# Output weights of the cross-attention loaded behind query weight slabs 17 to 19 instead of behind slab 16

### Which function is being tuned?

```python
mix = _hybrid_mixer(x, w_in[l], b_fox_f[l], lb_table[l], hgrn_norm_g[l], w_out[l])
x = _layer_norm(ALPHA * x + mix, ln1_g[l], ln1_b[l])
xa = _memory_cross_attention(x, mem, xa_wq[l], xa_wkv[l], xa_wo[l])
x = _layer_norm(ALPHA * x + xa, ln2_g[l], ln2_b[l])
ff = _conv_ffn(x, ffn_w_up[l], ffn_conv_w[l], ffn_conv_b[l], ffn_w_down[l])
x = _layer_norm(ALPHA * x + ff, ln3_g[l], ln3_b[l])

def _memory_cross_attention(x, mem, wq, wkv, wo):
    q = _heads(jnp.einsum('bsd,dc->bsc', x, wq), XATTN_HEADS, XATTN_HEAD_DIM)
    kv = jnp.einsum('bmd,dc->bmc', mem, wkv)
    k, v = jnp.split(kv, 2, axis=-1)
    ...
    logits = jnp.einsum('bhqd,bhmd->bhqm', q, k).astype(jnp.float32) / math.sqrt(XATTN_HEAD_DIM)
    p = jax.nn.softmax(logits, axis=-1)
    o = jnp.einsum('bhqm,bhmd->bhqd', p.astype(v.dtype), v)
    return jnp.einsum('bsc,cd->bsd', _merge(o), wo)
```

### What was edited?

In GpSimd's program the wait for the last matmul of the mixer's output projection and the load behind it stand after the issue of slab 19, and no longer after that of slab 16.

```diff
                 for n in range(24):
                     if n >= 4:
                         wait_slab_used(e, n - 4)
                     e.dma_start(out=WU[n % 4][:].rearrange("p c n -> p (c n)"), in_=wslab[n]).then_inc(*slab_in[n % 4](n))
-                    if n == 16:
+                    if n == 19:
                         e.wait_ge(*y_ps.past(0, NT - 1, 1))
                         e.dma_start(out=W[:].rearrange("p c n -> p (c n)"), in_=woP).then_inc(*wo_in())
```

### What does the profiler show before the change?

One profiled execution on the slowest core, in us unless ns is written; L12 is line 12 of the kernel. 1 busy time (PEld: TensorE's weight loads), 2 busy tenths in 40 slices (PEclk: granted clock), 3 DMA queues, 4 the chain that ended last, 5 costly groups with the idle time before them and its releaser, 6 DMA issues.

```text
span 1458.9 us, 34290 instructions; the slowest of 8 cores (1440.7 to 1458.9 us)
## 1 busy us (share of the span) xinstructions
PE 1359.0 (93%) x10837; PEld 773.7 (53%) x10837; DVE 898.1 (62%) x1771; ACT 926.4 (63%) x1601; POOL 327.1 (22%) x365
## 2 busy tenths in 40 slices
PE   2899999999999999999599699999999999989997
PEld 1566656656665666655255354445555555544443
DVE  1665565566556746752477154997888888844444
ACT  0268876898879988999277135787666666631111
POOL 1202121234222421220111000004454444520000
PEclk8999999999999999997799899999999999999999
DMA  9263323622361533120664510233333333312332
GB/s 147 46 101 60 59 47 72 110 38 53 60 110 31 88 60 56 34 47 15 146 159 117 101 30 16 87 131 88 51 63 53 61 59 52 65 52 87 116 115 101
DMA packets 29819, 108.75 MB, mean 75 GB/s; under 512 B 3560, under 2 KB 3944, under 8 KB 24400
## 3 DMA queue, kind: packets, MB, share of 16 engines
q0 software_dynamic: 19696, 69.61, 28.7%
q1 hardware_dynamic: 9952, 36.95, 7.2%
HBM read 159.37 MB, written 16.78 MB: 121 GB/s over the span
## 4 chain that ended last, share of the span: by engine, by line
PE 43%; ACT 2%; DMA 2%; issue 2%; DVE 2%; ACTq 0%; POOLq 0%; POOL 0%; DVEq 0%
PE ps L1593 21%; PE ps L1525 15%; PE ps L1548 4%; DMA at_WU<-wslab 2%; PE ps L1577 1%; ACT at_junk L1650 1%; PE ps L1559 1%; DVE at_y L1779 1%; ACT at_xb L1662 1%; PE ps L1535 0%; PE ps L1570 0%; PE ps L1509 0%; PE ps L1505 0%; ACT at_XT L1669 0%; DVE at_st L1783 0%
## 5 line engine op out<-in xcount | busy, mean ns | idle before, releaser
L907 ACT ACTIVATE sb_PT<-ps,sb_Bk 128x512 bf16<-128x512 f32 (+3 forms) x640 | 374.3, 662 | 68.5 <-PE ps L624 58.0
L1593 PE MATMUL ps<-at_XT,at_WU 128*128 128x413 bf16 (+1 forms) x1760 | 309.1, 338 | 0.9 <-DVE at_TA L1847 0.9
L1593 PEld LDWEIGHTS ps<-at_XT,at_WU 128*128 128x128 bf16 x1760 | 171.5, 98 | 137.4 <-issue 1.3
L1494 POOL TENSOR_TENSOR at_H<-at_TG,at_TA 128x411 bf16<-128x411 f32 (+1 forms) x110 | 116.4, 1058 | 252.7 <-ACT at_TG L1739 252.6
L1847 DVE SCALAR_TENSOR_TENSOR at_TG<-ps,sb_pp,at_TG 128x411 f32<-128x411 f32 (+1 forms) x220 | 140.8, 640 | 51.4 <-ACT at_TG L1731 51.4
L1525 PE MATMUL ps<-at_WD,at_H 128*128 128x512 bf16 x704 | 155.1, 384 | 4.7 <-POOL at_H L1494 4.7
L710 PE MATMUL ps<-sb_WA,at_xb 128*128 128x256 bf16 x1024 | 124.6, 276 | 21.0 <-DMA sb_WA<-winA 18.5
L1847 DVE SCALAR_TENSOR_TENSOR at_TA<-ps,sb_pp,at_TA 128x411 f32<-128x411 f32 (+1 forms) x220 | 139.8, 635 | 5.3 <-ACT at_TA L1731 5.3
L651 PE MATMUL ps<-sb_V,sb_PT 128*128 128x65 bf16 x2368 | 136.1, 198 | 7.2 <-ACT sb_PT L907 4.2
L651 PEld LDWEIGHTS ps<-sb_V,sb_PT 128*128 128x128 bf16 x2368 | 107.5, 100 | 54.9 <-issue 30.8
L624 PE MATMUL ps<-sb_QT,sb_KT 64*128 64x512 bf16 (+3 forms) x640 | 126.1, 384 | 0.8
(11 more groups left out here) (225 smaller groups left out, 2035.2 us busy)
## 6 DMA issues: line engine op xcount, KB each, us to landing
at_xb<-xP POOLq DMA_DIRECT2D x32, 1024.0 KB, 10.5
at_WU<-wslab POOLq DMA_DIRECT2D x68, 256.0 KB, 4.3
at_xin<-xn SPq DMA_DIRECT2D x16, 512.0 KB, 3.7
x2s<-at_X SPq DMA_DIRECT2D x16, 512.0 KB, 2.6
at_xo_in<-x2s SPq DMA_DIRECT2D x16, 512.0 KB, 4.2
out<-at_xo SPq DMA_DIRECT2D x16, 512.0 KB, 3.5
at_WD<-w_down POOLq DMA_DIRECT2D x22, 256.0 KB, 4.1
sb_WB<-winB POOLq DMA_DIRECT2D x4, 1024.0 KB, 18.9
```

Source lines behind the costliest of these rows:

```text
L907: e.activation(out=PT[no % NPT][:, 0:512 - off], in_=ps[sring.of.get((t, x), 0)][:, 0:512 - off], func=AF.Exp, scale=0.125, bias=Bk[j][:, ...
L1494: e.tensor_tensor(out=H[:, i, 411 * j:411 * j + m], in0=TG[k][:, 0:m], in1=TA[k][:, 0:m], op=ALU.mult).then_inc(*gated(i, j))
L1593: mm = e.matmul(ps[k][:, 0:w], WU[n % 4][:, c, :], XT[:, c, 411 * j:411 * j + w], start=(c == 0), stop=(c == NCH - 1))
```

### How long did it take before?

| | before |
|---|---|
| time, median of 3 runs | 1460.73 us (1458.98 to 1462.63) |
| the profiled execution's time | 1460.42 us |
| its span on the slowest core (core 0) | 1458.9 us |
| spans of all cores | 1440.7 to 1458.9 us |
| TensorE (PE) matmul busy | 1359.0 us (93%) |
| ScalarE (ACT) busy | 926.4 us (63%) |
| VectorE (DVE) busy | 898.1 us (62%) |
| GpSimd (POOL) busy | 327.1 us (22%) |
| share of TensorE in the chain that ended last | 43% |
| load of the slabs in that chain | 2% |
| mean granted TensorE clock, core 0 | 0.966 |

### What did the forecast say?

The prediction took TensorE's wait for slab 17's load as the cost where the change acts: 13.5 us of wait plus 2.3 us of half clock, 15.8 us, less 0.5 us for new waits, giving 1445.4 us (1442.5 to 1449.5).

### Did it help?

Faster: a run takes 0.97% less time than it did.

| | before | after |
|---|---|---|
| median | 1459.86 us (4 runs, 1457.54 to 1462.63) | 1445.74 us (4 runs, 1445.54 to 1447.63) |
| ratio | | 0.9903, 95% interval 0.9889 to 0.9916 |
| the profiled execution's own time | 1460.42 us | 1447.63 us |
| its span, slowest core | 1458.9 us (core 0) | 1446.1 us (core 1) |
| PE busy | 1359.0 us (93%) | 1357.9 us (94%) |

The kernel became faster by 14.1 us. PE's busy time hardly moved, so what went away is idle time, with a little of the busy time that ran at half clock.

The account below looks back on a forecast made before the run.

Parts of the forecast that it names:

- The slab waits behind the output weights, 13.46 us of TensorE's time: Before the first head's fifth query block, TensorE waits 13.46 us for slab 17, issued at 795.77 behind the 2 MB output weights.
- Half clock behind the wait costs 2.3 us more: From 815.83 to about 820.4 us, behind the wait, matmuls run at granted clock 0.50, costing 2.3 us more.
- The sum is 15.8 us, less 0.5 us for small new waits: Wait 13.5 plus half clock 2.3 gives a gain of 15.8 us, with 0.5 us taken off for small new waits.
- Every core shifts alike: All cores gain the same from the change, though their waits for slab 17 before were put at 10.0 to 13.8 us.
- Nothing absorbs the gain later: From the wait's end to 985 us TensorE is busy almost throughout at clock 1.00, so the gain stays whole.
- The way to the other side: Denser run halves the granted clock for some 40 us later, costing 20 us against 15.8, ending at 1465; chance of slower 0.02.

### Why was the prediction right, and the step of it that missed?

The main cause of the measured gain: TensorE no longer stands still for slab 17 of the query weights behind a 2 MB load (the output weights) that was first read 114.5 us after its issue. Before, it waited 10.0 to 13.8 us there, by core, and after the change on no core; the stretch from the first query matmul to the first score matmul shrank from 28.5 to 32.0 us to 15.9 us. With only the load moved behind slab 19, and GpSimd's wait for the end of the mixer's projection left in front of slab 17, the kernel took 1444.61 us (ratio 0.9903, as with the full change, 1445.74 us). With half of the load left in front it took 1454.16 us.

The forecast of 1445.4 us came within 0.4 us of the measured 1445.74 us in part by luck: it took off 15.3 us where 14.1 us went, and it started from 1460.73 us, the median of three runs, which is 0.9 us above that of four (1459.86 us).

- **The slab waits behind the output weights, 13.46 us of TensorE's time.** Right. Issued behind 2 MB the slab was in use only 16.6 to 20.4 us later, by core; issued at the same point of the kernel but ahead of the weights, it and the two slabs behind it took 5.7 us to land on the slowest core (median of the three), in time for a use 7.2 us into the queries. The prediction gave two reasons in one breath, that GpSimd had waited for the end of the mixer's projection before it issued the slab, and that the weights lay ahead. Only the second counts: with that wait of GpSimd kept and the order turned round TensorE had no wait left. The Trainium skill (DMA: Bandwidth & Descriptors, "Two DMAs through the same engine are not ordered") says that within one queue of one DMA engine descriptors start in order; the trace agrees, with 16.6 to 20.4 us behind the weights against 5.7 us ahead of them.
- **Half clock behind the wait costs 2.3 us more.** Right for the slowest core, and the runs show its cause. From the slab's first matmul to the first score matmul core 0 took 11.15 us before. With 64 extra matmuls put into the wait, it was 8.82 to 8.84 us on the six cores where TensorE then idled 3.12 us or less, and 10.30 and 10.50 us on the two where it idled longer. The difference is 2.3 us on core 0, and 1.6 to 2.6 us over the eight cores. The granted clock of 0.50 is the 1.2 GHz level; the Trainium skill (TensorE: Matmul & The Clock Gate, "What's actually happening") names it as the level of an idle array, and the trace agrees: with the extra matmuls in the wait the 0.50 behind it became 1.00 on core 0.
- **The sum is 15.8 us, less 0.5 us for small new waits.** The first part held: on core 0 the stretch from the first query matmul to the first score matmul shrank from 31.8 to 15.9 us. The small new waits did not come: after the change the stretch takes 15.9 us on every core, and TensorE's waits from the queries on name no DMA.
- **Every core shifts alike.** This step missed. The stretch shrank by 12.6 to 16.1 us, on average by 14.1, since the wait was 10.0 us on the core that began its queries first (781.8 us) and 13.5 to 13.8 us on the two slowest cores (795.2 and 793.4). Nor do the same cores stay slow: core 0's span fell by 20.3 us and core 5's rose by 0.2 between the two profiles, because the time at which a core reaches the queries, by work ahead of the change, differs from run to run. The slowest core after the change started its queries 3.1 us later than the slowest before, which took 3.1 of the 15.9 us in the profiled pair; the medians of the runs show 14.1 us.
- **Nothing absorbs the gain later.** Right. From the first score matmul to the end the slowest core took 631.9 us before and after.
- **The way to the other side**, a half clock for some 40 us later on: it did not come. The granted clock is 1.00 from 798 to 985 us on the slowest core.

The output weights themselves lost nothing: on that core they were issued at 798.40, landed 17.0 us later, and were first read at 896.9 us. (The prediction had their first use in the kernel before at 905; on core 0 it is at 909.76 us, which changes nothing.)

### What carries over to other kernels?

In a queue of loads, put what is needed next ahead of what is large and needed late; look at the order of the loads' first uses, not only at when each was issued. A load may be issued just before its use without harm (5.7 us of landing against 7.2 us of work here), but not behind 2 MB. An idle stretch of TensorE can cost more than its length: add what the matmuls behind it take at half clock. And measure such a change within each core, from one mark of its own timeline to another, as the span of a single core moved by up to 16.9 us from one run to another of the same kernel (core 4 of the kernel before, 1440.1 to 1457.0 us).

### What did the runs show that I had not expected?

- The wait for the same load grew with the time at which a core came to it: 10.0, 10.5, 11.3, 11.2, 11.6, 12.8, 13.8 and 13.5 us for cores that began their queries at 781.8, 784.5, 788.1, 789.9, 791.8, 792.0, 793.4 and 795.2 us. With 1 MB ahead it was 2.8 to 4.0 us on the three cores that began by 788.1 us and 6.5 to 9.5 us on the five that began later, in neither group strictly in the order of their times. What was slower there was the loading itself: from its first query matmul to the end of the wait core 0 moved 3.67 MB in 20.6 us (178 GB/s), core 5, the first to come, 3.74 MB in 17.3 us (216 GB/s). Why it was slower no run shows. The cores that come late are the ones that set the time.
- The 2 MB were not all that was being moved while the slab was awaited. SyncE's load of layer-norm parameters (1 MB, `at_gb<-lnp`) left at 799.75 us on core 0 of the kernel before. The DMA of that core from 795.2 to 815.83 us, by queue (packets, MB, share of the 16 engines) and by issue (KB each, median us to landing):

```profile
q0 software_dynamic: 418, 2.62, 73.7%
q1 hardware_dynamic: 144, 1.05, 14.6%
...
W<-woP POOLq DMA_DIRECT2D x1, 2048.0 KB, 18.0
at_gb<-lnp SPq DMA_DIRECT2D x1, 1024.0 KB, 15.0
at_WU<-wslab POOLq DMA_DIRECT2D x3, 256.0 KB, 20.5
```

  This load was at the same place in every kernel here, and with the output weights behind the slabs it left no wait. How much of the 10.0 to 13.8 us was due to it no run shows, as none moved it.
- A short wait already had its clock price: on the core that waited 3.36 us with 1 MB ahead, the path from the slab's first matmul to the first score matmul took 10.49 us, against 8.83 us on the one that waited 2.82 us. A wait of 3.4 us so cost about 5 us in all (3.36 + 10.49 - 8.83), not much less in clock than the waits of 10 to 13.8 us.
- Filling the wait with 64 matmuls kept the clock on six of the eight cores and brought nothing that its one run could show (1459.6 us). On the three cores that came last the slab was in use 21.4 to 22.0 us after their first query matmul, against 20.6 and 21.0 us on the two slowest before; no run shows why.
